# Six middle layer passes of a feed-forward computed with Strassen's seven half-size products

**Profiler page.** How to read it: one execution, slowest core, us unless ns; L and a number is a source line. 1 busy time by engine, 2 the same in 40 slices (tenths; PEclk the granted TensorE clock), 3 DMA queues, 4 the chain that set the end, 5 groups by cost and what they waited for, 6 DMA issues and landing times.

```text
span 1142.5 us, 22764 instructions
## 1 busy us (share of the span) xinstructions
PE 1116.3 (98%) x9642; PEld 1068.1 (93%) x9642; DVE 525.6 (46%) x970; ACT 429.6 (38%) x774; POOL 413.5 (36%) x210
## 2 busy tenths in 40 slices
PE   7999999999999999999999999999999999999995
PEld 7998978998999999999998599999999999999995
DVE  5889658763675535766103436431122122112237
ACT  6565314232144522337434426761133133214214
POOL 5433141011132433456642335554334333333302
PEclk9999999999999999999999999999999999999997
DMA  8224423001127222334547552233222222222102
GB/s 244 86 92 138 118 93 118 3 21 38 41 90 85 93 84 74 122 112 145 195 156 256 203 190 90 74 111 111 75 82 85 92 75 77 90 87 80 38 1 83
DMA packets 46863, 115.67 MB, mean 101 GB/s; under 512 B 15536, under 2 KB 18096, under 8 KB 46384
## 3 DMA queue, kind: packets, MB, share of 16 engines
q1 hardware_dynamic: 40880, 109.10, 29.4%
q10 hardware_dynamic: 5888, 5.18, 2.3%
HBM read 103.26 MB, written 7.53 MB: 97 GB/s over the span
## 4 chain that ended last, share of the span: by engine, by line
PE 88%; DVE 4%; ACT 4%; DMA 1%; SPq 1%; POOL 1%; issue 1%; ACTq 0%; DVEq 0%; POOLq 0%
PE bank L606 73%; PE bank L917 3%; PE bank L627 1%; PE bank L689 1%; PE bank L1107 1%; PE bank L1095 1%; PE bank L1077 1%; SPq L455 1%; ACT w_hi L1222 1%; DMA w_raw<-w 1%; ACT bank L1501 1%; PE bank L860 1%; PE bank L1051 1%; PE bank L975 1%; PE bank L974 1%
## 5 line engine op out<-in xcount | busy, mean ns | idle before, releaser
L544 POOL TENSOR_TENSOR w_lo<-w_raw,w_hi 128x1024 fp32r<-128x1024 f32 x68 | 169.1, 2488 | 345.2 <-ACT w_hi L1222 345.2
L606 PE MATMUL bank<-x_hi,w_hi 128*128 128x288 f32 x608 | 184.2, 303 | 0.0
L606 PE MATMUL bank<-x_lo,w_hi 128*128 128x288 f32 x608 | 179.4, 295 | 0.0
L606 PE MATMUL bank<-x_hi,w_lo 128*128 128x288 f32 x608 | 178.8, 294 | 0.0
L1222 ACT ACTIVATE w_hi<-w_raw 128x1024 fp32r<-128x1024 f32 x112 | 118.7, 1059 | 154.0 <-PE bank L606 117.9
L606 PEld LDWEIGHTS bank<-x_hi,w_hi 128*128 128x128 f32 x608 | 113.9, 187 | 5.8 <-issue 4.3
L606 PEld LDWEIGHTS bank<-x_hi,w_lo 128*128 128x128 f32 x608 | 114.4, 188 | 0.0
L606 PEld LDWEIGHTS bank<-x_lo,w_hi 128*128 128x128 f32 x608 | 114.2, 188 | 0.0
L586 POOL TENSOR_TENSOR w_lo<-w_raw,w_hi 128x1024 fp32r<-128x1024 f32 x28 | 67.1, 2397 | 101.3 <-ACT w_hi L1222 101.3
L586 POOL TENSOR_TENSOR w_lo_more<-w_raw,w_hi_more 128x1024 fp32r<-128x1024 f32 x28 | 67.1, 2398 | 100.6 <-ACT w_hi_more L1222 100.6
L606 PE MATMUL bank<-hid_hi,w_hi 128*128 128x288 f32 (+2 forms) x256 | 76.5, 299 | 0.0
(11 more groups left out here) (416 smaller groups left out, 3167.4 us busy)
## 6 DMA issues: line engine op xcount, KB each, us to landing
w_raw<-w SPq DMA_DIRECT2D x148, 512.0 KB, 3.5
kv<-kT SPq DMA_DIRECT2D x16, 512.0 KB, 7.1
kv<-v SPq DMA_DIRECT2D x16, 512.0 KB, 7.5
u<-u SPq DMA_DIRECT2D x32, 105.5 KB, 2.3
xraw<-xT SPq DMA_DIRECT2D x4, 576.0 KB, 7.2
sst<-sdelta SPq DMA_DIRECT2D x4, 512.0 KB, 6.0
sdelta_out<-sst ACTq DMA_DIRECT2D x4, 512.0 KB, 3.0
w_raw_third<-w SPq DMA_DIRECT2D x4, 512.0 KB, 3.5
```

Source lines behind the costliest of these rows:

```text
L544: nc.gpsimd.tensor_tensor(wlo[:, s], raw[:, s % RAW], whi[:, s].bitcast(f32), sub)\
L606: ins = nc.tensor.matmul(bank[:, 0:b - a], lhsT=w[:, kb], rhs=cols_of(m, kb, a, b), start=(opens and i == 0 and j == 0), stop=(closes and ...
```

**Starting point.**

| what | value |
|---|---|
| median of 3 runs | 1146.91 us (1145.67 to 1150.33) |
| profiled execution | span 1142.5 us |
| PE busy | 1116.3 us (98%), 9,642 matmuls |
| DVE, ACT, POOL busy | 525.6 (46%), 429.6 (38%), 413.5 (36%) us |
| line L606 (all GEMM matmuls) in the chain that ended last | 73% of the span |

**Reference program.**

```python
h = layer_norm(DEEPNORM_ALPHA * h + xo, p['ln2_g'], p['ln2_b'])
ff = jnp.square(jax.nn.relu(h @ p['w_ff1'])) @ p['w_ff2']   # 1024 -> 4096 -> 1024
y = layer_norm(DEEPNORM_ALPHA * h + ff, p['ln3_g'], p['ln3_b'])
```

**Patch.** Matrices are halved in input channels, output channels and token columns, and the seven products P1 to P7 (in Winograd's form of Strassen's algorithm) take the place of eight. A group is an output chunk p of the lower half with chunk p + 4: seven uses of half-width weights (4 blocks of 128), each 4 x 3 matmuls of 288 columns, 84 in all; there are 24 groups, four for each of the six passes, and no product covers all 576 columns. DVE makes four sums of weights for each group; ACT makes seven high parts, POOL five low parts and DVE two. The halves of the tokens need sums too (T3, T2, T4), with their own high and low parts, for every layer pass; in layer one they are made, like the relu and the square, out of the products. Four PSUM banks serve a group, and P3, P4 and P2 accumulate onto what P5, P7 and P1 left, once that has been read. Weight parts have one place for each use, so that of group g + 1 is written after the use in group g. Loops over quarters are unrolled, and semaphores serve a second time under other names.

```diff
+PAIRS = KB // 2
+FAST = [(layer, q, p) for layer, q in ((LAYER_TWO, 0), (LAYER_ONE, 1), (LAYER_TWO, 1), (LAYER_ONE, 2), (LAYER_TWO, 2),
+                                       (LAYER_ONE, 3)) for p in range(PAIRS)]
+USES = 7
+P1, P5, P7, P6, P3, P2, P4 = range(USES)
...
+    def place_free(g, k):
+        if g == 0:
+            return S("half_done"), 3 * KB + k // 2 + 1
+        return L("fast_done", USES * (g - 1) + k + 1)
...
+    def fast_banks(g):
+        return {use: ps[4 * (g % 2) + i] for use, i in ((P1, 0), (P2, 0), (P5, 1), (P3, 1), (P7, 2), (P4, 2), (P6, 3))}
...
     @block.tensor
+        def fast_group(g):
+            for k in range(USES):
+                pe.wait_ge(*(L("fast_lo_pool", POOL_LOWS * g + k + 1) if k < POOL_LOWS else
+                             L("fast_lo_dve", DVE_LOWS * g + k - POOL_LOWS + 1)))
...
+                if k == P3:
+                    pe.wait_ge(*(L("v_copied", turn_of(g) + 1) if is_one(g) else L("zv_taken", g + 1)))
+                if k == P2:
+                    pe.wait_ge(*L("x_copied", g + 1))
+                if k == P4:
+                    pe.wait_ge(*L("zv_taken", g + 1))
+                bank = fast_banks(g)[k]
+                for i in range(PAIRS):
+                    if FAST[g][2] == 0:
+                        moving_ready(g, k, i)
+                    hi, lo = moving(g, k, i)
+                    for j, (w, m) in enumerate(((fhi, hi), (fhi, lo), (flo, hi))):
+                        ins = nc.tensor.matmul(bank[:, 0:HALF], lhsT=w[:, k, i], rhs=m, ...)
+                ins.then_inc(S("fast_done"), 1)
-        quarter(0, KB, 2 * KB)
-        for q in range(1, QUARTERS - 1):
-            quarter(q, 0, 2 * KB)
-        quarter(QUARTERS - 1, 0, KB)
+        for g in range(len(FAST)):
+            fast_group(g)
...
     @block.scalar
+        for g in range(len(FAST)):
+            more = g + 1 < len(FAST)
+            if more:
+                fast_his(g + 1, P1, P1 + 1)
+            copies(g)                         # P1 of both layers, P5 of layer one, out of PSUM
+            if more:
+                fast_his(g + 1, P5, P3 + 1)
+            if g < PAIRS:
+                h2_turned_his(g)
+            if is_one(g):
+                hidden_rows(g)                # relu and square of three 128x288 parts
+            if more:
+                fast_his(g + 1, P2, P2 + 1)
+            if is_one(g):
+                last_rows_and_his(g)          # fourth relu and square; high parts: 576, 864 (T sums), 576
+            if more:
+                fast_his(g + 1, P4, P4 + 1)
...
     @block.vector
+        def fast_sum(g, i):                   # 128x512 each
...
+            if i < 3:
+                dve.wait_ge(*place_free(g, (P5, P7, P6)[i]))
...
+        def layer_one(g):
...
+            fast_sum(g + 1, 0); fast_sum(g + 1, 1)
+            dve.wait_ge(*fast_done(g, P7)); dve.wait_ge(*L("v_copied", n + 1))
+            V.tensor_tensor(high[:, B_HALF], high[:, B_HALF], bank[P7][:, 0:HALF], add).then_inc(S("zv_taken"), 1)
+            fast_sum(g + 1, 2)
+            u_ready(g)
...
+            V.tensor_tensor(high[:, B_HALF], high[:, B_HALF], own, add).then_inc(S("c22_ready"), 1)
+            fast_sum(g + 1, 3)
+            dve.wait_ge(*fast_done(g, P3))
+            V.tensor_tensor(mid, bank[P3][:, 0:HALF], own, add).then_inc(S("v_taken"), 1)
+            fast_low(g + 1, P2)
...                                           # T3, low half, T2 (288 each), P4's part, xa_lo (576), T4, t_lo (864)
+            fast_low(g + 1, P4)
+        def layer_two(g):
...
+            fast_sum(g + 1, 0)
+            fast_sum(g + 1, 1)
+            dve.wait_ge(*fast_done(g, P7))
+            r = res[:, p + PAIRS, B_HALF]
+            joined(q, r, bank[P7]).then_inc(S("z_joined"), 1)
+            dve.wait_ge(*L("z_joined", n + 1))
+            V.tensor_tensor(r, r, bank[P5][:, 0:HALF], add).then_inc(S("zv_taken"), 1)
+            fast_sum(g + 1, 2)
+            u_ready(g)
+            fast_sum(g + 1, 3)
+            dve.wait_ge(*fast_done(g, P3))
+            joined(q, res[:, p, B_HALF], bank[P3]).then_inc(S("v_taken"), 1)
+            fast_low(g + 1, P2)
...
+            joined(q, res[:, p, A_HALF], bank[P2]).then_inc(S("x_taken_two"), 1)
+            dve.wait_ge(*fast_done(g, P4))
+            joined(q, res[:, p + PAIRS, A_HALF], bank[P4]).then_inc(S("z_taken"), 1)
+            fast_low(g + 1, P4)
```

More of the change, by code:

```diff
@@ L54 @@
 LATE = C_FF + KB
+FINAL = CHUNKS - KB
 SLICES = 4
@@ L136, in build @@
     h1w = at("h1_whole", R2 + 18, [P, KB, TOK])
+    raw_b = at("w_raw_more", 40, [P, RAW, KB, P])
+    fhi = at("fast_hi", 8, [P, USES, PAIRS, P], f32r)
+    flo = at("fast_lo", 24, [P, USES, PAIRS, P], f32r)
+    t_hi, t_lo = at("t_hi", R0, [P, PAIRS, 3, HALF], f32r), at("t_lo", R0 + 16, [P, PAIRS, 3, HALF], f32r)
+    T3, T2, T4 = range(3)
+    f_sum, t_sum = at("fast_sum", 24, [P, USES, PAIRS, P]), at("t_sum", R0 + 16, [P, PAIRS, 3, HALF])
+    hid_f, h2b_f = at("hid_f", R2 + 18, [P, KB, TOK]), at("h2b_f", R1 + 9, [P, KB, HALF])
+    u2, b12 = at("u2", R0 + 32, [P, 2, HALF]), at("b12", R0 + 34.25, [P, HALF])
+    ht = [[at(f"h2_t{t}_{half}", kib + 4.5 * i, [P, PAIRS, HALF], f32r) for i, half in enumerate(("hi", "lo"))]
+          for t, kib in ((3, R1 + 27), (2, R1 + 18), (4, R3 + 36))]
+    ht_f = [at(f"h2_t{t}", kib + 4.5, [P, PAIRS, HALF]) for t, kib in ((3, R1 + 27), (2, R1 + 18), (4, R3 + 36))]
     hf = at("hid_first", R1 + 18, [P, KB, TOK])
@@ L264, in slot_of, with is_one, turn_of, chunks_of @@
         return c % (RING if c < C_XO else WIDE)
+    def is_one(g):
+        return FAST[g][0] == LAYER_ONE
+    def turn_of(g):
+        return len([1 for layer, _, _ in FAST[:g] if layer == FAST[g][0]])
+    def chunks_of(g):
+        layer, q, p = FAST[g]
+        c = C_FF + q * 2 * KB + (KB if layer == LAYER_TWO else 0) + p
+        return c, c + PAIRS
+    def raw_pair(g):
+        return (raw if g % 2 else raw_b)[:, 0], (raw if g % 2 else raw_b)[:, 1]
+    def raw_pair_loaded(g):
+        return S(f"fast_raw{g % 2}"), 32 * (g // 2 + 1)
+    def final_raw(n):
+        return (raw if n // RAW % 2 else raw_b)[:, n % RAW]
+    def final_raw_loaded(n):
+        k = n // RAW
+        return S(f"fast_raw{k % 2}"), 32 * (len(FAST) // 2 + k // 2 + 1)
+    def final_slot(n):
+        return (n + RING) % WIDE
+    def place_free(g, k):
+        if g == 0:
+            return S("half_done"), 3 * KB + k // 2 + 1
+        return L("fast_done", USES * (g - 1) + k + 1)
+    def fast_done(g, k):
+        return L("fast_done", USES * g + k + 1)
+    def fast_banks(g):
+        return {use: ps[4 * (g % 2) + i] for use, i in ((P1, 0), (P2, 0), (P5, 1), (P3, 1), (P7, 2), (P4, 2), (P6, 3))}
+    def x_emptied(g):
+        return L("x_taken_one" if is_one(g) else "x_taken_two", turn_of(g) + 1)
+    def whole(a):
+        return a.bitcast(f32)
     def cols_of(m, kb, a, b):
@@ L510, in _ @@
                         weights(C_XQ + 4 + 2 * i, C_XQ + 8 + 2 * i)
-        weights(C_XO + 4, CHUNKS)
+        weights(C_XO + 4, LATE)
+        for g in range(len(FAST)):
+            if g == 0:
+                sp.wait_ge(S("s_flip"), 2 * GROUPS)
+            elif g == 1:
+                sp.wait_ge(lo_ready, LATE)
+            else:
+                sp.wait_ge(*L("fast_sum", SUMS * (g - 1)))
+                sp.wait_ge(*L("fast_hi", USES * (g - 1)))
+                sp.wait_ge(*L("fast_lo_pool", POOL_LOWS * (g - 1)))
+                sp.wait_ge(*L("fast_lo_dve", DVE_LOWS * (g - 1)))
+            for c, place in zip(chunks_of(g), raw_pair(g)):
+                sp.dma_start(place, A["w"][c]).then_inc(S(f"fast_raw{g % 2}"), 16)
+        for n in range(KB):
+            if n % RAW == 0 and n < 2 * RAW:
+                g = len(FAST) - 2 + n // RAW
+                sp.wait_ge(*L("fast_sum", SUMS * (g + 1)))
+                sp.wait_ge(*L("fast_hi", USES * (g + 1)))
+                sp.wait_ge(*L("fast_lo_pool", POOL_LOWS * (g + 1)))
+                sp.wait_ge(*L("fast_lo_dve", DVE_LOWS * (g + 1)))
+            elif n >= 2 * RAW:
+                sp.wait_ge(*L("final_lo", n - 2 * RAW + 1))
+            sp.dma_start(final_raw(n), A["w"][FINAL + n]).then_inc(S(f"fast_raw{n // RAW % 2}"), 16)
         for i, part, what in ((2, LAST[0], "out"), (3, LAST[1], "aff")):
@@ L582, in _, with fast_lows @@
             h2_lo(1, j)
[L583 to L586, removed]
+        def fast_lows(g):
+            c0, c1 = raw_pair(g)
+            for k, src in ((P1, c0[:, 0:PAIRS]), (P5, f_sum[:, P5]), (P7, f_sum[:, P7]), (P6, f_sum[:, P6]),
+                           (P3, c1[:, 0:PAIRS])):
+                pool.wait_ge(*L("fast_hi", USES * g + k + 1))
+                if k == P5:
+                    pool.wait_ge(*L("fast_sum", SUMS * g + 3))
+                if k == P6:
+                    pool.wait_ge(*L("fast_sum", SUMS * g + 4))
+                nc.gpsimd.tensor_tensor(flo[:, k], src, whole(fhi[:, k]), sub).then_inc(S("fast_lo_pool"), 1)
```

(207 more changed lines are left out.)

110 lines of the change are left out of this document (100 added, 10 removed).

**Predicted.** The prediction took TensorE to bound the feed-forward: 1146.9 - 38 (fewer matmuls) + 8 (first-layer groups) + 8 (layer changes and entry) + 5 (second layer) = 1130 us; it forecast 1128 us, between 1112 and 1143.

**Outcome.** Slower: a run takes 5.7% more time than it did.

The changed kernel takes 1211.68 us (median of 4 runs, 1209.93 to 1216.63) against 1146.57 us before: ratio 1.057, 95% interval 1.054 to 1.060. It is slower by 65 us.

What follows compares the result with a forecast made beforehand.

Steps and rivals of the forecast that it cites:

- The gain: Six layer passes on TensorE: 2,304 matmuls become 2,016, and 288 fewer at 0.133 us save 38 us if TensorE stays fed.
- The loads: Per first-layer group of 11.1 us: ACT about 10.7 us of work, DVE about 10, POOL some 8.
- The first-layer groups: Eight groups building token sums last 12 to 12.5 us once the lead is used up, costing some 8 us in all.
- the changes of layer and the entry: Where the next group's tokens come out of the last products: 2 us each, some 8 us with the entry.
- the second layer: DVE's weight sum and two additions between third product's end and fifth's start: about 0.4 us lost, 5 us over twelve groups.
- The rival in the prediction: Every first-layer group becomes a 15 us ACT and DVE chain: 48 us against 38, 1157 us; slower by over 0.5%: 0.08.

**Why the prediction of 1128 us was wrong.**

The kernel was forecast to gain 19 us and lost 65. The main cause: two engines' work was counted side by side that can't run side by side. DVE's instructions with both operands in SBUF and POOL's reading instructions wait for each other. With POOL's instructions in the groups cut to the first 8 of every 128 or 288 columns, DVE's untouched 128x512 sums fell from means of 1.24 and 1.74 us to 0.70 and 0.68 and the kernel from 1211.7 to 1146.9 us: 65 us. With POOL's weight low parts replaced by fills, which write as much and read nothing, the sums beside them took 0.68 us as well and the kernel 1165.2 (one run).

**The gain: 38 us, right in mechanism, slightly large.** 288 matmuls fewer at 0.133 us. With DVE, ACT and POOL all cut short, the kernel took 1112.4 us against 1145.9 before: 33.5 us. The six passes went from 306 to 270.9 us, of which 2.1 are a wait at the entry.

**The loads: DVE about 10 us and POOL about 8 in a group of 11.1. This step failed.** Each sum was about right for an undisturbed engine (128x512 was put at 0.69 on DVE and measured 0.68), but both were held against 11.1 us separately, and their overlap was taken to cost nothing. What collides runs one after the other. At undisturbed durations, in a first-layer group with token sums, DVE's six of 512 (0.61 from start to start), five of 288 (0.37), one of 576 and one of 864 (together 1.8) make 7.3 us; POOL's five of 1.3 and one of 1.4 make 7.9. That is an estimate of 15 us for 11.1. Seven of the eight such groups took 15.4 to 19.0 us, and one 11.2. With POOL's instructions cut short the longest took 15.4 and the others 11.2 to 13.9.

In a second-layer group the loss has one place. The prediction put a weight sum of 0.69 us and two additions between the end of P7 and the start of P3, 1.59 us in all, and 0.4 us of loss. Beside POOL's low parts that one sum took 1.59 to 1.67 us, TensorE waited 1.0 to 1.1 us, and the six groups that don't stand at a change of layer in the second and third quarter took 12.4 to 12.5 us each; with POOL's instructions cut short the sum took 0.69 and the groups 11.5, as forecast.

The profile before had the sign. Its low part of the hidden tokens takes 0.76 us in 24 places (L2393) and up to 1.97 in eight others (L2385, mean 1.43), with the same shape. DVE, then POOL, of the kernel before:

```profile
762.15 1.95 DVE L2385 TENSOR_TENSOR hid_lo<-hid_first,hid_hi 128x576 fp32r<-128x576 f32 x1 [2.19 <-ACT hid_first L1666]
```

```profile
761.08 2.40 POOL L586 TENSOR_TENSOR w_lo_more<-w_raw,w_hi_more 128x1024 fp32r<-128x1024 f32 x1 [1.74 <-ACT w_hi_more L1222]
```

POOL ends at 763.48, DVE at 764.10: 0.62 us later, about the time that the instruction needs. The prediction took 0.76 for the price and didn't ask why the mean of the other line was 1.43.

The Trainium skill, "SBUF — State Buffer", section "Who interferes with whom", has the rule: a DVE instruction with two SBUF inputs contends with a GpSimd instruction that reads SBUF, "not with one that only writes it", over a shared port pair that is "an exclusive lock". This case's traces agree: DVE's sums took 0.68 us beside fills and 1.74 beside reads; sums cut to 32 columns ended 0.04 to 0.05 us after POOL's instruction; and where a DVE instruction was at work first and none followed, it kept its undisturbed duration and POOL's low part took 1.73 to 1.76 us instead of 1.29.

**The first-layer groups: 12 to 12.5 us, 8 us in all; the changes of layer and the entry: 8 us; the second layer: 5 us.** Sum of stalls foretold: 21. Measured: 99. By groups, beyond 11.15 us each, 105: layer one lost 56, the two changes from layer one to layer two with the entry 25, and the rest of layer two 24. Of these 24, 16 fell to the three groups that also make the token sums of the residual, which the 5 us for the second layer didn't count; with POOL's instructions cut short they took 11.5 us like the others. The changes from layer two to layer one cost nothing in two of three places (groups of 11.2 us); those from one to two cost 9 and 8 us. Without POOL's work 34.5 us are left: in that run layer one lost 16 us, the two changes of layer and the entry 17, and the rest of layer two 3. So the second-layer term was about right for undisturbed engines, and the terms for layer one and for the changes of layer were half of what even undisturbed hand-overs cost.

**A term that was missing: the clock.** Where TensorE waited, its granted clock fell behind the waits (0.90 in the stretch, 0.78 between 1000 and 1040 us), and 231 of its 2,016 matmuls started 0.24 us apart instead of 0.13. In the second-layer groups whose only wait was one of 1.0 to 1.1 us it stayed at 1.00. TensorE was busy for 33 us more than at full clock. Some of that falls into time in which it would have waited anyway; how much of it the end shows wasn't separated.

**The rival in the prediction**, a chain of ACT and DVE of 15 us in twelve first-layer groups and 1157 us, named the right side but not the cause, and only part of the place: of the 105 us the second-layer groups, those at the changes of layer among them, lost 49.

**The sum.** The terms add up to 1130 us; the forecast said 1128 and gave no reason for the 2 us between.

**What to carry to other kernels.**

Before work is put on DVE and POOL to relieve TensorE, add up DVE's instructions with two SBUF operands and POOL's reading ones as if they were one engine, and hold the sum against the time that the matmuls leave; here it was 15 us against 11.2. Then ask which of the colliding instructions stands right before something TensorE waits for: one sum of 0.69 us that took 1.6 made a group of 11.5 us one of 12.4. Look in the trace before for one line whose duration isn't constant, and see what ran beside the long ones. Trading TensorE's work for element-wise work pays only as long as the waits that it brings stay below what it saves: an eighth of the matmuls of a stretch was worth 33.5 us, and the wait for one late copy in nine of the groups alone came to 32.7.

**What the runs showed that I had not expected.**

- A DVE sum cut from 512 to 32 columns still took 1.24 us beside POOL (0.22 with POOL short), and ended right behind POOL's instruction, so smaller pieces do not escape a wait of this kind.
- POOL is held up too: its low parts of 128x512 took 1.3 us where DVE was quiet and up to 1.76 where a DVE instruction with both operands in SBUF had started first.
- Fills by POOL (0.53 us for 128x512) left DVE's 0.68 us sums untouched.
- Waits of a few microseconds went with a lower clock: at 886.4 us, after a wait of 4.1 us and some eight matmuls at the full rate, the distance between matmuls went from 0.13 to 0.24 us and came back at 889.7, with TensorE busy all the while. The granted clock of the window from 884 to 888 us was 0.78; the levels are 1.2 and 2.4 GHz.
